# Two transformer blocks in split fp32: the gate's diagonal behind the convolution, decay exponentials one filler tile later, two projection copies ahead of the features

### What is the reference?

```python
# first block, each of 2 layers: decay of the gated linear attention
log_a = log_sigmoid(glr @ w_gla_a2 + b_gla_a) / 16
b_cum = cumsum(log_a within chunks of 64)
kv = einsum(kc * exp(b_end - b_cum), vc);  a = exp(b_end)
...
# first block, FFN of a layer ("up", "down")
u, g = split(h2 @ w_up, 2)                     # 1024 -> 2 x 2816
u = causal_dwconv(u, w_conv, b_conv)           # 3 taps
y = (silu(u) * g) @ w_down                     # 2816 -> 1024
x = x + gate2 * y                              # gate2: a vector of 1024
...
# second block, end of each of 2 layers (after FFN "f2", layer norm)
x = x + sigmoid(x @ ple_wg + ple_bg) * (p @ ple_wp)
```

### What was edited?

In both layers of the first block: VectorE writes the diagonal after block 10 (and, in layer 0, after the next layer's modulation) where it wrote it inside block 8; TensorE's gate matmuls move from behind block 9 to behind the third of the down product's 18 main steps; ScalarE rounds the weights that step 1 of the down product frees before it copies the gate. In `decays` all three engines get one more `yield`: ScalarE's exponentials come one filler step later, and on all engines one more filler step lies ahead of `retention`. At the f2 sites, two of the four copies of `p @ ple_wp` come ahead of the eight feature roundings and the others behind the third and fifth of them, where they came behind the second, fourth, sixth and eighth.

```diff
             def decays(l):            # TensorE
...
                 yield
                 yield
                 yield
+                yield
...
             def conv_ffn(l):          # TensorE
...
                         block(u, (S, "conv", l, n))
                         block(g, (V, "val", "up", l, n))
-                    if n == 9:
+                for i, _ in enumerate(row_steps(f"down{l}", g_pair, KF, lambda k: V["g", "up", l, k // 2])):
+                    if i == 2:
                         gate_rows(f"down{l}")
-                rows_product(f"down{l}", g_pair, KF, lambda k: V["g", "up", l, k // 2])
                 site(f"down{l}")
...
             def site(sec, nk, between=None):      # ScalarE
...
+                    if between is not None:
+                        between(0)
+                        between(1)
                     for k in range(KD):
                         act.wait_ge(*V["y32", sec, k])
                         go(pair[0][:, k, :], norm.y32[:, k % 2, :], ACT.Copy, "h_hi", sec, k)
-                        if between is not None and k % 2:
-                            between(k // 2)
+                        if between is not None and k in (2, 4):
+                            between(1 + k // 2)
...
             def decays(l):            # ScalarE
...
                 go(t3, t3, ACT.Ln, "gla_ln", l, bias=one_col)
+                yield
                 yield
                 for j in range(2):
                     act.wait_ge(*V["gla_d", l, j])
...
             def conv_ffn(l):          # ScalarE
...
+                round_weights(limit(group_at(f"down{l}", 1)))
                 gate_rows(f"down{l}")
                 site(f"down{l}", KF)
...
             def decays(l):            # VectorE
...
                 yield
+                yield
...
             def conv_ffn(l):          # VectorE
...
-                    if n == 8:
-                        diagonal(f"down{l}")
                     cut_weights(limit(end_of[g]))
...
                 if l + 1 < DEPTH:
                     modulated(l + 1, 0, 16)
+                diagonal(f"down{l}")
                 site(f"down{l}", KF)
```

### What does the profiler show before the change?

The page is one execution under the profiler, slowest core; times in us unless marked ns, Lnnn a source line. Parts: engine busy times, 40 slices in busy tenths (PEclk is TensorE's granted clock), DMA queues, the critical chain, the costliest instruction groups (busy, mean ns, idle before and its releaser), DMA issues.

```text
span 2353.5 us, 37437 instructions
## 1 busy us (share of the span) xinstructions
PE 2225.4 (95%) x15226; PEld 2040.3 (87%) x15226; DVE 1513.2 (64%) x1994; ACT 1151.1 (49%) x1514; POOL 11.0 (0%) x24
## 2 busy tenths in 40 slices
PE   1999999999899999999999989999999899989998
PEld 1888998987788998998997979987997898969985
DVE  6766578775766578765555786547554775567545
ACT  2554545553545545653443664435443754445443
POOL 0000000000000000000000000000000000000000
PEclk9999899999999999999999999999999999989998
DMA  7655556665566555655554346544554421126560
GB/s 278 220 189 204 187 181 214 226 223 179 179 209 214 187 182 190 196 187 183 194 180 161 117 155 244 179 161 163 196 188 152 130 78 57 52 90 227 182 188 35
DMA packets 109915, 409.31 MB, mean 174 GB/s; under 512 B 12305, under 2 KB 12305, under 8 KB 108209
## 3 DMA queue, kind: packets, MB, share of 16 engines
q1 hardware_dynamic: 107568, 392.22, 48.9%
q0 software_dynamic: 2176, 14.71, 1.7%
HBM read 405.83 MB, written 1.05 MB: 173 GB/s over the span
## 4 chain that ended last, share of the span: by engine, by line
PE 76%; DVE 14%; ACT 4%; issue 4%; DMA 1%; DVEq 0%; SPq 0%; ACTq 0%
PE psum L626 16%; PE psum L627 15%; PE psum L628 15%; PE psum L705 5%; PE psum L706 5%; PE psum L707 5%; DVE cut_lo L1844 3%; DVE work L1801 2%; DVE work L1812 2%; ACT work L1266 2%; PE psum L1064 2%; ACT cut_hi L1275 1%; DVE work L1808 1%; DMA raw<-in_stream 1%; DVE raw L1856 1%
## 5 line engine op out<-in xcount | busy, mean ns | idle before, releaser
L1844 DVE TENSOR_TENSOR cut_lo<-raw,cut_hi 128x1024 fp32r<-128x1024 f32 x649 | 779.5, 1221 | 478.0 <-ACT cut_hi L1275 477.1
L626 PE MATMUL psum<-h_hi,cut_hi 128*128 128x256 f32 x3328 | 961.6, 289 | 22.0 <-DVE cut_lo L1844 15.0
L627 PE MATMUL psum<-h_lo,cut_hi 128*128 128x256 f32 x3328 | 952.2, 286 | 0.0
L628 PE MATMUL psum<-h_hi,cut_lo 128*128 128x256 f32 x3328 | 951.4, 286 | 0.0
L1275 ACT ACTIVATE cut_hi<-raw 128x1024 fp32r<-128x1024 f32 x649 | 665.5, 1053 | 487.7 <-PE psum L628 266.9
L626 PEld LDWEIGHTS psum<-h_hi,cut_hi 128*128 128x128 f32 x3328 | 647.8, 195 | 35.0 <-issue 24.1
L627 PEld LDWEIGHTS psum<-h_lo,cut_hi 128*128 128x128 f32 x3328 | 648.1, 195 | 1.0 <-issue 1.0
L628 PEld LDWEIGHTS psum<-h_hi,cut_lo 128*128 128x128 f32 x3328 | 647.6, 195 | 0.0
L705 PE MATMUL psum<-cut_hi,g_hi 128*128 128x512 f32 x656 | 259.4, 395 | 3.5 <-DVE cut_lo L1844 2.9
L706 PE MATMUL psum<-cut_lo,g_hi 128*128 128x512 f32 x656 | 258.1, 393 | 0.0
L707 PE MATMUL psum<-cut_hi,g_lo 128*128 128x512 f32 x656 | 258.0, 393 | 0.0
(11 more groups left out here) (172 smaller groups left out, 1909.3 us busy)
## 6 DMA issues: line engine op xcount, KB each, us to landing
raw<-in_stream SPq DMA_DIRECT2D x745, 512.0 KB, 4.3
work<-in_ln_rows POOLq DMA_DIRECT2D x6, 1024.0 KB, 5.1
work<-in_tab POOLq DMA_DIRECT2D x2, 1664.0 KB, 7.1
work<-in_tabc POOLq DMA_DIRECT2D x1, 1088.0 KB, 5.2
x_tok<-in_x POOLq DMA_DIRECT2D x1, 1024.0 KB, 10.0
work<-in_taba POOLq DMA_DIRECT2D x1, 1024.0 KB, 5.1
out<-x_tok SPq DMA_DIRECT2D x1, 1024.0 KB, 3.9
work<-in_c_row SPq DMA_DIRECT2D x1, 512.0 KB, 3.8
```

What stands on the lines that cost most here:

```text
L626: pe.matmul(out, hi, pair[0][:, k, :], start=first, stop=False)
L627: pe.matmul(out, hi, pair[1][:, k, :], start=False, stop=False)
L628: third = pe.matmul(out, lo, pair[0][:, k, :], start=False, stop=last)
L1844: dve.tensor_tensor(cut_lo[slot_of[n]], raw[s % RAW_SLOTS][:, :, :], cut_hi[slot_of[n]].bitcast(F32), ALU.subtract).then_inc(*LO(n))
```

### How long did it take before?

| what | value |
|---|---|
| median of three runs | 2355.87 us |
| profiled execution: its time / its span | 2355.25 / 2353.5 us |
| granted TensorE clock, mean | 0.971 |
| TensorE matmul (PE) busy | 2225.4 us, 95% |
| VectorE (DVE) busy | 1513.2 us, 64% |
| ScalarE (ACT) busy | 1151.1 us, 49% |
| DMA | 409.31 MB, mean 174 GB/s |
| eight diagonal tiles on DVE | 2.54 us in layer 1 (from 1011.76) |
| the 16 gate matmuls on PE | 1.95 us in layer 1 (from 1023.38) |
| next matmul of block 10, then of the down product, layer 1 | 1025.2, 1036.68 us |
| granted clock in 500 to 504, 504 to 508 and 508 to 512 us | 0.50, 0.90, 1.00 |

### What was expected?

The prediction took TensorE (95% busy) to bound the kernel, so that only its waits count. Its terms summed to 2355.9 + 9.5 - 5.5 - 2 = 2357.9 us; it gave 2358 us, 8 times in 10 within 2347 to 2367.

### What happened to the run time?

The edit cost 0.66% of the run time.

The changed kernel took 2371.59 us (median of ten runs, 2360.53 to 2373.09) where the kernel before took 2356.33 us in the runs beside it (median of ten, 2344.10 to 2367.11). The ratio is 1.0066 with a 95% interval of 1.0045 to 1.0087: 15.3 us slower by the medians. The profiled execution took 2372.35 us with a span of 2370.5 us and a mean granted clock of 0.968.

A forecast was written before the change was run, and what follows sets the result against it.

The forecast's parts named there:

- +9.5 us for the diagonal: Layer 0 gate: TensorE waits some 15 us for the late diagonal, idles into half clock; about 9.5 us lost.
- -5.5 us for the copies: f2 sites: two early copies are free, TensorE's waits of 3.0 and 2.4 us go; about 5.5 us won.
- -2 us for the decays: Both layers: VectorE's 1.88 us wait goes, first rotation products come behind TensorE's former stall; 2 us won in all.
- In layer 1 no wait was forecast: Layer 1 gate: diagonal ready near 1042.6, TensorE there at 1043.1, so no change.
- The prediction's way to slower: Long idle keeps half clock longer, displaced rotations cost 2 us per layer, copies give nothing: 2370 us; slower: 0.09.

### Why was the prediction wrong?

The prediction was 2358 us, no change that counts, from three terms: +9.5 us for the diagonal, -5.5 us for the copies, -2 us for the decays. The kernel became 15.3 us slower, a ratio of 1.0066 (1.0045 to 1.0087). The first term was right. The steps that failed are the other two: for the decays and for the copies the prediction counted TensorE's or VectorE's wait as won without following what TensorE waits for next. Neither gain came, and the decays' was a loss of 6.2 us.

**The main cause: the diagonal is written too late.** VectorE runs a block behind TensorE at the end of layer 0's convolution. With the diagonal behind block 10 and behind the modulation, VectorE finished it at 533.56 us, while TensorE was done with the third step of the down product near 518.5. TensorE waited 15.11 us at the gate (5.68 before, when the diagonal was in block 8) and came back at 1.2 GHz. With the gate's part alone (the diagonal late, the gate matmuls inside the down product) the kernel took 2365.12 us for 2352.44, a ratio of 1.0054 (1.0034 to 1.0074), with the same wait of 15.1 us, and layer 0's stretch grew by 10.4 us. With the same change of TensorE and ScalarE, but the diagonal left in block 8, the wait was gone and the kernel was faster than before, 2352.71 us for 2357.64, 0.9974 (0.9954 to 0.9994). The Trainium skill, page "PSUM — Partial Sum Buffer", section "Engine vs sequencer instructions", says that VectorE's queue is strictly first in, first out; by that rule, and the trace agrees, 2.5 us of tiles placed at the end of the queue wait for everything ahead of them, here the rest of block 8 and two whole blocks of about 12 us each: VectorE began the diagonal at 527.30 us with the gate's part alone, at 496.84 before.

This step of the prediction was sound, in its mechanism and its numbers: it put the diagonal's end near 529.6 us, TensorE at the gate near 514, the fourth step at 533.5 and the loss at 9.5 us. With the gate's part alone the diagonal was ready at 529.84 us, TensorE had waited since 514.8, and the fourth step began at 533.33; the stretch grew by 10.4 us. In the trace of the whole change, which came to this place some 4 us late, the diagonal ended at 533.56, the wait was 15.11 and the stretch grew by 10.6 us. In layer 1 no wait was forecast, with 0.5 us to spare, and none was there: the diagonal was ready at 1060.01 us and TensorE's gate matmuls began at 1060.51.

**The decays: the step that failed.** The prediction counted the 1.88 us that VectorE waits for ScalarE's rounding as gone in each layer, and set against them only the rotation products leaving TensorE's stall. That wait did go (in layer 0 VectorE began the remainder at 89.36 us with the decays' part alone, at 91.30 before), but it was not what counted. The prediction did not follow VectorE through the further filler step. The chain that counts goes from the rotation products (TensorE) over twelve rotation instructions (VectorE, 8.9 us) to the retention scores (TensorE). With the further step TensorE makes the first products only behind all of rv, and VectorE has 3.4 us of weight remainders and modulation between the rotations of q and those of k. The last rotation ended at 111.16 us with the decays' part alone, 107.01 before, although the weights for rv were ready sooner. TensorE waited 4.1 us for the heads in each layer where it had waited 1.4 and 1.7, and still 3.2 and 5.1 us for the weights of the projection rv (3.5 and 5.7 before). Two long waits, and the clock fell after both: in layer 0 of this kernel matmuls of rv took 0.63 us from 92.3 us on, 0.40 just before, and the granted clock was 0.57 from 112 to 116 us. The stretch grew by 3.2 and 3.0 us, in the whole change by 3.1 and 3.1: 6.2 us lost where 2 were counted as won.

With the further step alone layer 0 lost 7.0 us; with the later exponentials alone no gain was measured (ratio 1.0010, 0.9986 to 1.0033) and layer 0 took 1.6 us more. So the further step is the cost, and the later exponentials earn nothing by themselves because the scores wait for VectorE next. It is the two waits together that tell, not the one for the heads: in layer 0 they are 4.8 us before, 5.8 with the later exponentials alone (stretch +1.6), 7.3 with both (+3.2) and 9.3 with the further step alone (+7.0). And in the kernel with only the copies' part, whose decays are untouched, the heads' wait in layer 1 was 4.2 us too, with 3.7 at rv (1.7 and 5.7 before), and the stretch grew by 1.0 us.

**The copies: a wait that only moved.** The prediction took the 3.0 and 2.4 us that TensorE waited for the copies' banks as won in full. They did go, but the product then waited 4.3 and 4.0 us for a weight group whose remainder VectorE forms behind the features. That remainder, and not the banks, set the product's pace: with the copies' part alone the third weight group began only 1.15 us sooner, 0.45 of them from ahead of the site, its first matmuls ran at the lower clock (0.63 us each for 0.40), and the kernel was level (2354.28 us for 2352.44, 1.0007, 0.9984 to 1.0031). The two sites took 0.7 and 0.1 us longer there, 2.2 and 0.3 in the whole change. In layer 0 of the latter the granted clock was lower once more in the midst of the busy product (0.65 from 1632 to 1636 us); why it was so there and not before was not found, so of the 2.2 us some 1.5 are not shown to come from the copies.

**Sum and range.** By stretches of the profiles the parts are +10.6 for the diagonal, +6.2 for the decays and +2.5 for the stretches of the copies, less 2.3 us elsewhere, 17.0 us in all. The prediction's way to slower, 2370 us, had nearly these terms (the long idle, the displaced rotations, no gain from the copies) and 9 chances in 100. The range ended at 2367 us, below the 2371.59 measured, because two waits were taken as gains without asking what the engine would wait for next.

### What carries over to other kernels?

Before a wait on the busiest engine is counted as a gain, look for the event that it will meet next: a bank wait hid a weight wait here, and a weight wait hid a wait for rotated heads. When work moves later in an in-order queue, compare the end of that whole queue with the time at which its reader arrives: move the reader and leave the writer where it is, as the kernel with the diagonal left in block 8 did (0.9974). In a woven schedule one further step for all engines is not neutral, since it puts a filler step between links of a chain that ran without a gap.

### What did the runs show of the hardware?

The cost of a wait of TensorE is more than its length. After a wait of 5.68 us (before) and one of 15.11 us (after) the 16 gate matmuls took the same 3.78 us at 1.2 GHz (granted clock 0.50), against 1.95 at 2.4 GHz. Waits of 4.1 us also cost: after the one for the rotated heads in the kernel after, the granted clock was 0.57 from 112 to 116 us. The Trainium skill, page "TensorE: Matmul & The Clock Gate", section "HAM oscillation — how this bites in real kernels", warns of such idle gaps between bursts of matmuls; the traces agree as far as the falls behind these waits go. They also show falls with no wait of TensorE: from 232 to 264 us it was busy throughout in all eight profiles, at a granted clock of 0.57 to 0.83 in windows of 8 us.

Not expected was how far the clock differs between executions in stretches in which TensorE never waits: from 745 to 835 us TensorE was busy for all 90 us in every profile, and the granted clock was 0.96 in the kernel before, 0.96 to 0.98 in five others and 0.87 in the two kernels with half of the decays' part. The figures stay the same when the window is moved with the start of the layer, so by this difference of 0.09 over 90 us some 8 us (an estimate) went to code that no edit touched. Whether the earlier shift in time brings this on, or chance, the runs do not settle.
